# Block entry of a decoder trunk: norm statistics in column groups, joined one unit later, and three of eight residual additions on GpSimd

**Trace summary.** The page is one execution under the profiler, slowest core; times in us unless marked ns, Lnnn a source line. Parts: engine busy times, 40 slices in busy tenths (PEclk is TensorE's granted clock), DMA queues, the critical chain, the costliest instruction groups (busy, mean ns, idle before and its releaser), DMA issues.

```text
span 1759.7 us, 32468 instructions
## 1 busy us (share of the span) xinstructions
PE 1715.4 (97%) x14050; PEld 1636.3 (93%) x14050; DVE 997.8 (57%) x1206; ACT 795.9 (45%) x972; POOL 265.9 (15%) x163
## 2 busy tenths in 40 slices
PE   8999999999998999999999999999999989999998
PEld 7999999988886999999999999999888879999998
DVE  5444336758588554553364453567585874644533
ACT  5444235433475454442354432544335653644423
POOL 0111000032324001110011110000403330111100
PEclk9999999999999999999999999999999999999999
DMA  5444443544545435444434444345446354345442
GB/s 154 145 155 154 143 147 109 167 147 137 162 148 149 140 96 167 143 143 154 157 104 159 145 143 150 116 144 157 138 145 174 103 178 135 106 144 165 143 144 77
DMA packets 237499, 250.37 MB, mean 142 GB/s; under 512 B 6936, under 2 KB 221664, under 8 KB 237398
## 3 DMA queue, kind: packets, MB, share of 16 engines
q1 hardware_dynamic: 199280, 230.18, 41.0%
q10 hardware_dynamic: 38118, 18.72, 3.8%
HBM read 228.36 MB, written 20.52 MB: 141 GB/s over the span
## 4 chain that ended last, share of the span: by engine, by line
PE 85%; DVE 7%; ACT 5%; issue 2%; POOL 0%; ACTq 0%; DVEq 0%
PE PS L1630 25%; PE PS L1632 25%; PE PS L1631 25%; ACT WH L696 1%; DVE ACC L1345 1%; DVE WL L1117 1%; PE PS L1882 1%; PE PS L1747 1%; PE PS L1663 1%; DVE MS L1257 1%; DVE X L1262 1%; PE PS L2022 1%; PE PS L2005 1%; PE PS L1871 1%; ACT ACC L869 0%
## 5 line engine op out<-in xcount | busy, mean ns | idle before, releaser
L1117 DVE TENSOR_TENSOR WL<-RAW,WH 128x2048 fp32r<-128x2048 f32 x200 | 465.5, 2328 | 422.6 <-ACT WH L696 422.2
L1630 PE MATMUL PS<-XH,WH 128*128 128x320 f32 x2140 | 677.7, 317 | 7.8 <-DVE SIN L1410 2.5
L1632 PE MATMUL PS<-XH,WL 128*128 128x320 f32 x2140 | 662.2, 309 | 0.0
L1631 PE MATMUL PS<-XL,WH 128*128 128x320 f32 x2140 | 662.1, 309 | 0.0
L696 ACT ACTIVATE WH<-RAW 128x2048 fp32r<-128x2048 f32 x200 | 382.5, 1912 | 522.5 <-PE PS L1632 522.1
L1630 PEld LDWEIGHTS PS<-XH,WH 128*128 128x128 f32 x2140 | 402.8, 188 | 35.2 <-issue 16.5
L1631 PEld LDWEIGHTS PS<-XL,WH 128*128 128x128 f32 x2140 | 403.0, 188 | 2.1 <-issue 0.4
L1632 PEld LDWEIGHTS PS<-XH,WL 128*128 128x128 f32 x2140 | 402.7, 188 | 0.0
L1630 PE MATMUL PS<-HH,WH 128*128 (+1 forms) x1054 | 329.1, 312 | 1.6 <-issue 1.4
L1632 PE MATMUL PS<-HH,WL 128*128 (+1 forms) x1054 | 325.7, 309 | 0.0
L1631 PE MATMUL PS<-HL,WH 128*128 (+1 forms) x1054 | 325.7, 309 | 0.0
(11 more groups left out here) (311 smaller groups left out, 1592.0 us busy)
## 6 DMA issues: line engine op xcount, KB each, us to landing
RAW<-w_in SPq DMA_DIRECT2D x52, 1024.0 KB, 5.3
RAW<-ffn_w_gate SPq DMA_DIRECT2D x44, 1024.0 KB, 5.2
RAW<-ffn_w_up SPq DMA_DIRECT2D x44, 1024.0 KB, 5.3
RAW<-ffn_w_down SPq DMA_DIRECT2D x44, 1024.0 KB, 4.9
RAW<-w_out SPq DMA_DIRECT2D x16, 1024.0 KB, 5.0
SIN<-state_ssm SPq DMA_DIRECT2D x16, 512.0 KB, 4.1
ssm_sample<-SIN SPq DMA_DIRECT2D x16, 512.0 KB, 4.5
SIN<-state_hgrn ACTq DMA_DIRECT2D x12, 512.0 KB, 5.0
```

The costliest lines, as they stand in the source:

```text
L1117: V.tensor_tensor(WL[:, slot, :], RAW[:, slot, :], WH[:, slot, :].bitcast(F32), ALU.subtract).then_inc(lo_ready.sem, 1)
L1630: pe.matmul(out, wh, hi, start=first, stop=False)
L1631: pe.matmul(out, wh, lo, start=False, stop=False)
L1632: return pe.matmul(out, wl, hi, start=False, stop=last_)
```

**Starting point.**

| what | value |
|---|---|
| median of three runs | 1761.69 us (1756.27 to 1762.85) |
| the profiled execution | 1761.56 us |
| its span, first to last instruction | 1759.7 us |
| mean granted TensorE clock | 0.995 |
| busy: TensorE, VectorE, ScalarE, GpSimd | 97%, 57%, 45%, 15% |
| chain that ended last | TensorE 85%, VectorE 7%, ScalarE 5% |

**Task.**

```
def _rmsnorm(x, w):
    y = xf * lax.rsqrt(jnp.mean(xf * xf, axis=-1, keepdims=True) + EPS)
    return y * w

h = x + 0.5 * _rmsnorm(_swiglu(_rmsnorm(x, gains[0]), f1g, f1u, f1d), gains[1])
m, ... = _mixer(_rmsnorm(h, gains[2]), ...)
h = h + _rmsnorm(m, gains[3])
h = h + 0.5 * _rmsnorm(_swiglu(_rmsnorm(h, gains[4]), f2g, f2u, f2d), gains[5])
```

**Modification.** The statistics of an entry are made in two steps. After the fourth and after the eighth tile TensorE issues four matmuls, each with 32 columns of ones into its own 32 partitions of bank 4 (STAT), so that four tiles' sums stand side by side; the second four add to the first. ScalarE copies that bank to SQ, and in the middle of the second unit (after 12 of its 48 dense matmuls) TensorE joins the partitions with one full matmul of ones (`joined_stat`). Each sum then counts 32 times, which the logarithm's scale of 1/(32 D) takes out. The tiles come in the order 0 to 7. In `by_arrival` the four matmuls with a tile's high part stand before the wait for its low part. In `post_norm` the additions of tiles 2, 4 and 6 go to GpSimd (`adds`), and the first addition stands ahead of the second scale.

```diff
-ENTRY, END = (7, 0, 1, 2, 3, 4, 5, 6), tuple(range(DT_))
+ENTRY, END = tuple(range(DT_)), tuple(range(DT_))
+STAT = 4
+POOL_ADDS, DVE_ADDS = (2, 4, 6), (0, 1, 3, 5, 7)
...
+        def adds(l, i):
+            for n in POOL_ADDS:
+                k = ENTRY[n]
+                pool.wait_ge(scaled_ready.sem, scaled_ready.after(l, 8 * i + n + 1))
+                nc.gpsimd.tensor_tensor(X[:, k], X[:, k], MS[:, k], ALU.add).then_inc(xp_ready.sem, 1)
...
             ffn(l, 0)
+            adds(l, 0)
             for g in range(2):
                 hgrn(l, g)
             mamba(l)
+            adds(l, 1)
             ffn(l, 1)
+            if l + 1 < LAYERS:
+                adds(l, 2)
...
-            inverse_root(l, 2 * i + 1, RINV[:], PS[:, 7, 0:T])
+            act.wait_ge(stat_ready.sem, stat_ready.after(l, 3 * i + 1))
+            copy(SQ[:, ENTRY[0]], PS[:, STAT, 0:T]).then_inc(presq_ready.sem, 1)
+            inverse_root(l, 2 * i + 1, 3 * i + 2, 32 * D, RINV[:], PS[:, STAT, 0:T])
...
             def add(n):
+                if n in POOL_ADDS and not (i == 2 and l + 1 == LAYERS):
+                    return
...
             for n in range(DT_):
-                if n + 1 < DT_:
+                if n and n + 1 < DT_:
                     scale(n + 1)
                 add(n)
+                if n == 0:
+                    scale(1)
                 if n:
                     low(n - 1)
...
             for n, k in enumerate(ENTRY):
...
+                pe.wait_ge(rounded.sem, rounded.after(l, before + n + 1))
+                for s, b in enumerate(banks):
+                    c = slice(k * 256 + s * P, k * 256 + s * P + P)
...
+                    pe.matmul(PS[:, b, 0:T], WH[:, slot, c], hi[:, k], start=(n == 0), stop=False)
+                    pe.matmul(PS[:, b, 0:T], WL[:, slot, c], hi[:, k], start=False, stop=False)
+                low_ready(n)
+                for s, b in enumerate(banks):
+                    c = slice(k * 256 + s * P, k * 256 + s * P + P)
+                    q = pe.matmul(PS[:, b, 0:T], WH[:, slot, c], lo[:, k], start=False, stop=(n == DT_ - 1))
...
-                pe.wait_ge(presq_ready.sem, presq_ready.after(l, 8 * i + n + 1))
-                q = pe.matmul(PS[:, 7, 0:T], ONES[:], SQ[:, k], start=(n == 0), stop=(n == DT_ - 1))
+                if n % 4 == 3:
+                    pe.wait_ge(presq_ready.sem, presq_ready.after(l, 9 * i + n + 1))
+                    for j, kk in enumerate(ENTRY[n - 3:n + 1]):
+                        q = pe.matmul(PS[32 * j:32 * j + 32, STAT, 0:T], ONES[:, 0:32], SQ[:, kk], start=(n == 3), stop=(n > 3))
...
+        def joined_stat(l, i):
+
+            pe.wait_ge(presq_ready.sem, presq_ready.after(l, 9 * i + 9))
+            pe.matmul(PS[:, STAT, 0:T], ONES[:], SQ[:, ENTRY[0]], start=True, stop=True).then_inc(stat_ready.sem, 1)
...
-            by_columns(l, unit(up + 1), (2, 3))
+            half_unit(l, unit(up + 1), 2, 0, range(0, 4))
+            joined_stat(l, 2 * f)
+            half_unit(l, unit(up + 1), 2, 0, range(4, 8))
+            half_unit(l, unit(up + 1), 3, 1)
             with pe.Fori(0, 5) as i:
...
+                pe.wait_ge(root_ready.sem, root_ready.after(l, 4 * f + 1))
                 by_columns(l, unit(up + 2, i, 4), (4, 5))
-                pe.wait_ge(root_ready.sem, root_ready.after(l, 4 * f + 1))
```

More of the change, by code:

```diff
@@ L736, in x_of, with inverse_root @@
         def x_of(l, i, n):
[L738 to L743, removed]
+            if n in POOL_ADDS and (i or l):
+                act.wait_ge(xp_ready.sem, xp_ready.after(l, 3 * i - 3 + POOL_ADDS.index(n) + 1))
+            else:
+                act.wait_ge(x_ready.sem, x_ready.after(l, 5 * i - 5 + DVE_ADDS.index(n) + 1) if i or l else x_ready.before)
+        def inverse_root(l, n, at, count, to, ps):
+            act.wait_ge(stat_ready.sem, stat_ready.after(l, at))
+            nc.scalar.activation(to, ps, ACT.Ln, bias=EPST[:], scale=1.0 / count).then_inc(root_ready.sem, 1)
             act.wait_ge(root_ready.sem, root_ready.after(l, n))
@@ L1643, in by_arrival, with low_ready @@
         def by_arrival(l, u, banks, i):
+            def low_ready(n):
+                if i == 1:
+                    pe.wait_ge(al_ready.sem, al_ready.after(l, n + 1))
+                else:
+                    pe.wait_ge(xl_ready.sem, xl_ready.after(l, SPLIT_AT[i] + n + 1))
             slot, n, _ = u
             pe.wait_ge(lo_ready.sem, lo_ready.after(l, n) + 1)
-            hi, lo, rounded, ready, before = (HH, HL, ah_ready, al_ready, 0) if i == 1 else (XH, XL, xh_ready, xl_ready, SPLIT_AT[i])
+            hi, lo, rounded, before = (HH, HL, ah_ready, 0) if i == 1 else (XH, XL, xh_ready, SPLIT_AT[i])
@@ new lines, in by_arrival @@
+                for s, b in enumerate(banks):
+                    c = slice(k * 256 + s * P, k * 256 + s * P + P)
+                    if n == 0 and s and (l or i):
+                        pe.wait_ge(scaled_ready.sem, scaled_ready.after(l, 8 * i - 6))
+                    pe.matmul(PS[:, b, 0:T], WH[:, slot, c], hi[:, k], start=(n == 0), stop=False)
[4 more added lines that the diff above has]
+                    q = pe.matmul(PS[:, b, 0:T], WH[:, slot, c], lo[:, k], start=False, stop=(n == DT_ - 1))
@@ L1664, in by_arrival, with half_unit @@
             q.then_inc(stat_ready.sem, 1)
-        def half_unit(l, u, bank, s, part=range(DT_)):
+        def joined_stat(l, i):
+            pe.wait_ge(presq_ready.sem, presq_ready.after(l, 9 * i + 9))
+            pe.matmul(PS[:, STAT, 0:T], ONES[:], SQ[:, ENTRY[0]], start=True, stop=True).then_inc(stat_ready.sem, 1)
+        def half_unit(l, u, bank, s, part=range(DT_), hi=XH, lo=XL):
             slot, n, _ = u
@@ L1670, in half_unit @@
             for k in part:
[L1671 removed]
+                q = dense(PS[:, bank, 0:T], slot, k * 256 + s * P, hi[:, k], lo[:, k], k == 0, k == DT_ - 1)
             if s and part[-1] == DT_ - 1:
@@ L1767, in first_heads @@
                     by_arrival(l, unit(U_IN), (0, 1), 1)
-                elif c < 3:
+                elif c == 1:
+                    half_unit(l, unit(U_IN + 1), 2, 0, range(0, 4), HH, HL)
+                    joined_stat(l, 1)
+                    half_unit(l, unit(U_IN + 1), 2, 0, range(4, 8), HH, HL)
+                    half_unit(l, unit(U_IN + 1), 3, 1, range(0, 8), HH, HL)
+                elif c == 2:
+                    pe.wait_ge(root_ready.sem, root_ready.after(l, 3))
                     by_columns(l, unit(U_IN + c), (2 * c, 2 * c + 1), HH, HL)
@@ L2084, in _ @@
         for c in range(4):
-            pe.wait_ge(x_ready.sem, x_ready.after(LAYERS, 0) - 6 + 2 * c)
+            pe.wait_ge(x_ready.sem, x_ready.after(LAYERS, 0) - 3 + 2 * c)
             for kk in range(2):
```

9 lines of the change are left out of this document (5 added, 4 removed).

**After the run.** About level: a run takes 0.22% more time than it did.

| | median | lowest to highest |
|---|---|---|
| before | 1760.99 us | 1756.27 to 1762.85 |
| after | 1763.33 us | 1760.92 to 1765.36 |

The ratio after to before is 1.0022, with a 95% interval of 1.0013 to 1.0031: 3.9 us slower (2.3 to 5.5); the two medians of the table lie 2.3 us apart. That is within the 0.5% band, in the range, and less than the 6.6 us of the forecast. The profiled execution's span went from 1759.7 to 1763.0 us.

The account below looks back on a forecast made before the run. TensorE, busy 97%, was taken to bound the kernel where it waits at block entries. Three FFN entries +5.9, two mixer +1.6, opening -1.0, output +0.1 made +6.6 on 1761.56: 1768.2 us, range 1760 to 1774.

Parts of the forecast that it names:

- The chain behind the join: FFN entry: later logarithm delays third unit's weights to 9.25 us after second unit's start; TensorE waits 1.56 us.
- The statistics: First unit of an entry: eight products, 4.3 us, become two rounds of 0.65; TensorE loses 3.0 us of work.
- The opening: Program's first entry, no VectorE queue in front: 3.0 us gained at second unit, 1.97 given back; -1.0 us.
- The rival in which they decide: Statistics savings arrive in full, 2.5 us in each of six entries: 1746.7 us, faster; chance 0.05.
- in series: Rival: the statistics' column groups run one after the other, 2.16 us a round; 1773 us; chance 0.03.
- VectorE's queue: Entry behind a norm: VectorE's work up to second unit's low weights decides; second unit starts at 14.28 us against 14.30.
- three holds: Behind a norm: each addition moved to GpSimd makes VectorE stand still 0.73 us; three make 2.2 where 1.2 was saved.
- The length of an addition: Behind a norm: one moved addition on GpSimd taken as 0.92 us, between 0.81 and 1.03.
- that estimate: Addition of 0.70 us from the skill's figure: hold 0.52, second unit 0.57 earlier, sum 1765.4 us.
- The mixer: Two entries into the mixer: later root delays the fourth unit's weights by 0.84 us, less 0.02; twice, +1.6 us.
- The longer hold: Rival: a GpSimd addition takes 1.2 us, hold 1.0, five entries behind a norm lose +4.5 more; 1772.7 us; chance 0.20.
- The rival without a hold: VectorE goes first at each border; its last operation behind a norm ends 1.05 us earlier, five times: 1763 us; chance 0.12.

Follow-up runs that it names:

- the additions on VectorE: The changed kernel with its three GpSimd additions given back to VectorE, grouped statistics and join kept; ratio 1.0033 to the kernel before.
- the three alterations: Changed kernel with join after 6 matmuls, third unit's high weights ahead of the logarithm, second unit's low weights in two halves; 1753.29 us, ratio 0.9961.

**Why the prediction was right, and where its sizes were off.**

*The chain behind the join* was the decisive step, and it held: third unit 9.25 us behind the second forecast, 9.24 measured; logarithm at 2.60; idle 1.56 forecast, 1.39 in the trace. Moving the join (in both directions) and taking the weights' conversion out of the chain each moved the time as this step says.

*The statistics* behaved as costed: a grouped round of four filled some 0.7 us (0.65). The opening, with no VectorE queue in front, gained 3.8 at the second unit (3.0) and 1.7 at the third (1.0) in the profile of after, but 2.6 and 0.5 in that of the additions on VectorE, whose first unit starts when before's does; the second pair is the cleaner comparison. The rival in which they decide fell as the prediction argued: TensorE is through at R + 13.11, as the three alterations show, 1.2 us ahead of before. In the changed kernel it spends 0.80 of that waiting for VectorE's last operation. The 3.0 us of work that it lost became no larger lead because it waits inside the first unit as well, for the two stretched low parts:

```profile
640.67 0.56 PE L1690 MATMUL PS<-XL,WH 128*128 128x320 f32 x2 [0.88 <-DVE XL L1258]
...
643.53 0.56 PE L1690 MATMUL PS<-XL,WH 128*128 128x320 f32 x2 [0.80 <-DVE XL L1258]
```

The groups did not run in series: a round is over in 0.74 us, not in 2.16.

*VectorE's queue* is where the sizes were off. I had three holds of 0.73, together 2.19. They were 0.61, 0.62 and 0.15, together 1.38: the third addition runs mostly into the time in which VectorE waits for ScalarE anyway. In turn that wait shrank only from 0.60 to 0.38, where I had it vanish; by the prediction's own sum some 0.75 us of waiting were left in the queue and not 0.26. The holds were put 0.81 too long and the waits 0.49 too short, so part of the error cancelled by luck. VectorE's queue got 0.07 longer (13.86 to 13.93) and not 0.40, and the second unit, which then follows it at once, came 0.36 earlier and not 0.02. Times five, that is 1.7 of the 1.9 us between +6.6 and +4.7. The rest is small: the opening 0.6 lower, and +0.1 an entry behind a norm because the third unit of an FFN takes 7.14 us behind its wait and the mixer's chain came 0.11 later.

The length of an addition was the mis-sized term behind the holds. I had 0.92 us; the first addition's row ends 0.72 us after the VectorE addition beside which it starts (640.27 against 639.55), and the holds were 0.61 and not 0.73. The Trainium skill, page "GPSIMD Engine Reference", section "Performance versus the Vector engine", has 4497 ns for 2048 columns, from which the prediction's estimate was 0.70 for such an addition. The trace agrees, with 0.72, and the sum by that estimate, 1765.4, was nearer than mine. The Trainium skill, page "Perfetto Trace Analysis", section "Optimizing Scalar/DVE Operations", says that moving work between the two engines may not help, since they share an SBUF read port. The experiments agree: 0.76 of 0.81 us came back.

*The mixer* had +0.84 from the later root, less 0.02; measured +0.95 at the chain, less 0.36: +0.59.

*Rivals.* The longer hold did not come. The rival without a hold gave 1763, near the measured median, but by a mechanism that is not there: the holds stand in the trace. It would have put the second unit 1.05 earlier than the forecast, near R + 13.3; the kernel with additions of one column starts it there (13.23), the changed kernel at 13.98. As a difference its time is +1.4 us, below the measured 2.3 to 5.5.

What stays open: the entries sum to 0.8 us more than the runs' middle value, and to 1.5 more than the 3.3 by which the two profiled executions differ. In the profile of before the clock of TensorE was at its lower level in two stretches of layer 1's mixer, in which the profile of after had it at 1.00 (before, then after, columns as above):

```profile
1399.90:1403.30 3.40, 3.40 (x47) 0.50 0.07 19
1423.80:1430.60 6.80, 5.29 (x44) 0.50 0.73 218
...
1397.00:1403.00 6.00, 4.92 (x30) 1.00 0.01 3
1410.00:1430.00 20.00, 18.09 (x236) 1.00 0.60 170
```

From the unit start ahead of these stretches to the next one, the kernel before takes 64.57 us (1379.81 to 1444.38) and the changed kernel 60.86 (1384.26 to 1445.12): 3.7 us that the change did not bring. The changed kernel loses 1.5 us in the same way earlier in that mixer (10.81 us from 1295.54 to the next unit, at a mean granted clock of 0.84, against 9.27). Such stretches lie at different places in other profiles, so the spans of two single profiles compare only to some 3 us, while the unit starts counted from R repeat from entry to entry. How often the runs have them is not known.

**What to carry to other kernels.**

When a result is made later on purpose, list what is queued behind its consumer on every engine, and move ahead what does not need the result: one weight conversion behind a logarithm cost here some 6 us (1.0022 against 0.9988), and another place for it, or for one matmul, turned a loss into a gain. An addition moved from VectorE to GpSimd did not save its VectorE time here, where VectorE's next operation had two SBUF inputs and was stretched from 0.54 to 1.15 us; look for such rows first. And two halves of a change must be run apart: one may be harmless only because the other gives it slack.

**What the runs showed that I had not expected.**

In the kernel with the join after 24 matmuls, a wait of 3.15 us on TensorE was followed by a stretch at granted clock below 1.00, down to 0.50, in two FFN entries out of three, which cost 1.4 and 1.6 us on top of the delay, and the opening's wait of 3.31 cost 1.4; the changed kernel's waits of 1.39 us had no such stretch behind them. And a low half made in two strided operations cost 0.06 us more than in one, so cutting an operation by what its consumer needs first was nearly free here.
